# Early weights' low parts and second-half squares on GpSimd, scale and shift on ScalarE, later loads of x's second half

**Trace summary.** How to read it: one execution, slowest core, us unless ns; L and a number is a source line. 1 busy time by engine, 2 the same in 40 slices (tenths; PEclk the granted TensorE clock), 3 DMA queues, 4 the chain that set the end, 5 groups by cost and what they waited for, 6 DMA issues and landing times.

```text
span 287.8 us, 3820 instructions; the slowest of 8 cores (286.3 to 287.8 us)
## 1 busy us (share of the span) xinstructions
PE 274.3 (95%) x1497; PEld 219.3 (76%) x1497; DVE 164.7 (57%) x268; ACT 127.8 (44%) x220; POOL 7.1 (2%) x15
## 2 busy tenths in 40 slices
PE   6898989999999999999999999999999999999990
PEld 4466768888888888988988797889886777768660
DVE  1658999852879663366778895945641620200233
ACT  2745557552862455333645665544623622112211
POOL 2020000001000000000000000000000000000101
PEclk9979999999999999999999999999999999999998
DMA  6999999930017041553948543052004999920001
GB/s 160 299 326 309 302 347 337 326 121 0 2 5 214 2 165 54 192 102 114 290 137 301 191 176 147 0 221 73 2 0 130 302 304 306 396 97 0 2 0 73
DMA packets 12933, 46.96 MB, mean 163 GB/s; under 512 B 1615, under 2 KB 1743, under 8 KB 12400
## 3 DMA queue, kind: packets, MB, share of 16 engines
q1 hardware_dynamic: 12680, 46.46, 49.4%
q10 hardware_dynamic: 236, 0.27, 0.4%
HBM read 46.16 MB, written 0.56 MB: 162 GB/s over the span
## 4 chain that ended last, share of the span: by engine, by line
PE 64%; DVE 15%; issue 9%; ACT 5%; DMA 3%; POOL 1%; SPq 0%; POOLq 0%; ACTq 0%; DVEq 0%
PE pp L987 14%; PE pp L979 11%; PE z L987 7%; PE pp L1000 6%; PE z L990 6%; PE pp L990 4%; DMA x<-in_x 3%; PE pp L1149 3%; PE z L1185 3%; DVE p L838 3%; DVE ada_sb L713 2%; PE pp L948 2%; PE pp L1162 2%; PE z L1120 2%; PE z L1121 1%
## 5 line engine op out<-in xcount | busy, mean ns | idle before, releaser
L987 PE MATMUL pp<-h_hi,w_hi 128*128 128x512 f32 x96 | 35.9, 401 | 0.0
L987 PE MATMUL pp<-h_hi,w_lo 128*128 128x512 f32 x96 | 34.9, 390 | 0.0
L987 PE MATMUL pp<-h_lo,w_hi 128*128 128x512 f32 x96 | 34.8, 390 | 0.0
L979 PE MATMUL pp<-at_all,raw 128*128 128x448 f32 (+7 forms) x128 | 33.9, 412 | 0.0
L979 PEld LDWEIGHTS pp<-at_all,raw 128*128 128x128 f32 x128 | 21.3, 190 | 9.3 <-issue 6.1
L820 DVE TENSOR_TENSOR_SCAN keep<-keep,edge_bf 128x1024 f32<-128x1024 f32 x8 | 18.3, 2292 | 12.3 <-ACT keep L567 12.2
L763 DVE TENSOR_TENSOR kk<-pp,kk 64x512 fp32r<-64x512 f32 x24 | 16.5, 689 | 15.3 <-ACT kk L523 14.8
L1000 PEld LDWEIGHTS pp<-own,raw 128*128 128x128 f32 x192 | 22.5, 192 | 0.5
L1000 PE MATMUL pp<-own,raw 128*128 128x128 f32 x192 | 22.7, 275 | 0.0
L987 PEld LDWEIGHTS pp<-h_hi,w_lo 128*128 128x128 f32 x96 | 18.0, 188 | 3.9
L987 PEld LDWEIGHTS pp<-h_hi,w_hi 128*128 128x128 f32 x96 | 18.0, 188 | 3.5
(11 more groups left out here) (152 smaller groups left out, 504.3 us busy)
## 6 DMA issues: line engine op xcount, KB each, us to landing
raw<-in_pieces SPq DMA_DIRECT2D x44, 512.0 KB, 7.5
ada_sb<-in_ada SPq DMA_DIRECT2D x16, 512.0 KB, 10.3
wo<-in_wo SPq DMA_DIRECT2D x4, 1024.0 KB, 19.2
x<-in_x SPq DMA_DIRECT2D x7, 512.0 KB, 9.2
bias<-tv_dram SPq DMA_DIRECT2D x4, 512.0 KB, 7.1
wv<-in_wv SPq DMA_DIRECT2D x4, 512.0 KB, 6.9
x<-in_x SPq DMA_DIRECT2D x2, 256.0 KB, 9.5
gate_b<-in_bg SPq DMA_DIRECT2D x1, 512.0 KB, 16.9
```

The lines of the kernel that those rows point to most:

```text
L979: return t_.matmul(dst, plain(wg, k)[:, c0:c0 + P], attn, skip_group_check=True, **flags)
L987: return t_.matmul(banks[bank], ww[:, k, c0:c0 + P], hh[:, k, b * HALF:(b + 1) * HALF], skip_group_check=True, **flags)
```

**Old kernel.**

| what | value |
|---|---|
| time, median of 3 runs | 291.59 us (290.18 to 314.38) |
| the profiled execution's own time, and its span | 289.9 us, 287.8 us |
| first matmul of k-steps 1 to 7 | 28.07, 33.27, 39.11, 45.71, 52.31, 58.92, 65.53 us |
| first matmul of the unit behind them, last one of it | 71.36, 76.8 us |
| VectorE busy, 25 to 50 us; TensorE busy, 40 to 100 us | 24.80 of 25 us; all |
| DMA share, 15 to 60 us, and from 60 to 85 us | 0.93 to 1.00; under 0.05 |
| GpSimd busy, whole span | 7.1 us |
| TensorE's granted clock, 20 to 100 us | 1.00 |

**Task.**

```python
mod = jax.nn.silu(c) @ w_ada[l] + b_ada[l]
shift, scl, gate = jnp.split(mod, 3, axis=-1)
h = rmsnorm(x, norm_g[l]) * (1.0 + scl[:, None, :]) + shift[:, None, :]
proj = h @ w_in[l]                 # (1024, 1024) @ (1024, 4096), float32
...
y = jnp.concatenate([o_da * jax.nn.silu(g_da), o_sb * jax.nn.silu(g_sb)], axis=-1) @ w_out[l]
x = x + gate[:, None, :] * y       # o_da, o_sb: two kinds of causal attention over proj
```

**Change tried.** GpSimd subtracts the second of the two weight tiles of each early k-step (`we_lo`, 8 of 128x512) and adds the squares of x's second half into one tile (7 of 128x512). TensorE then sums only that tile (8 instructions for 64), behind all the k-steps. ScalarE makes shift and scale from the dot products (two operations of one column for each k-step). The loads of x's second half stand behind pieces 5, 6 and 7 (two) in the queue, which was behind 3 to 6; the squares follow k-steps 5, 6 and 7. The second half's normalizer is broadcast in the middle of the unit behind the k-steps, which was inside k-step 7.

```diff
-SQUARE_AFTER = {3: (0, 1), 4: (2, 3), 5: (4, 5), 6: (6, 7)}
+SQUARE_AFTER = {5: (0, 1), 6: (2, 3), 7: (4, 5, 6, 7)}
...
             for k in range(2, KT):
                 load_piece(k)
-                if k == 3:
-
+                if k + 1 < KT:
+                    load_ada(k + 1)
+                if k == 5:
                     sp.wait_ge(st_tv, 16)
                     sp.wait_ge(sum_done, 1)
-                if 3 <= k < 7:
-                    load_x1(k - 3)
-                if k + 1 < KT:
-                    load_ada(k + 1)
+                if k >= 5:
+                    load_x1(k - 5)
+            load_x1(3)
...
+            def add_squares(k):
+
+                if k == 0:
+                    return
+                pool.wait_ge(x_sq, KT + k + 1)
+                if k > 1:
+                    pool.wait_ge(x1_acc, k - 1)
+                g.tensor_tensor(acc, acc, squares[(k - 1) % 2], ALU.add).then_inc(x1_acc, 1)
+
+            rstd_x(0)
+            for k in range(KT):
+
+                pool.wait_ge(w_hi_ok, split_count(k))
+                r, hi, lo = raw_parts(k)[1]
+                g.tensor_tensor(lo, r, hi, ALU.subtract).then_inc(we_lo_ok, 1)
+                if k >= 5:
+                    add_squares(2 * (k - 5))
+                    add_squares(2 * (k - 5) + 1)
+            add_squares(6)
+            add_squares(7)
+            rstd_x(1)
...
+            def modulation(k):
+                act.wait_ge(ada_used, 2 * k + 2)
+                s.activation(shift_col[:, k:k + 1], mod_raw[:, k:k + 1], ACT.Identity, bias=bsh_col[:, k:k + 1]).then_inc(mod_ok, 1)
+                s.activation(a_col[:, k:k + 1], mod_raw[:, KT + k:KT + k + 1], ACT.Identity, bias=bg_col[:, k:k + 1],
+                             scale=g_col[:, k:k + 1]).then_inc(mod_ok, 1)
...
             def split_lo(p):
-                dve.wait_ge(w_hi_ok, split_count(p))
-                for r, hi, lo in raw_parts(p):
-                    v.tensor_tensor(lo, r, hi, ALU.subtract).then_inc(w_lo_ok, 1)
+                r, hi, lo = raw_parts(p)[0]
+                dve.wait_ge(w_hi_ok, split_count(p) - ops_of(p) + 1)
+                v.tensor_tensor(lo, r, hi, ALU.subtract).then_inc(w_lo_ok, 1)
...
-            def modulation(k):
-
+            def dots(k):
                 ada_dot(k, 0)
                 ada_dot(k, 1)
-                dve.wait_ge(ada_used, 2 * k + 2)
-                v.tensor_scalar(shift_col[:, k:k + 1], mod_raw[:, k:k + 1], bsh_col[:, k:k + 1], None, ALU.add).then_inc(mod_ok, 1)
-                v.tensor_scalar(a_col[:, k:k + 1], mod_raw[:, KT + k:KT + k + 1], b1_col[:, k:k + 1], g_col[:, k:k + 1],
-                                ALU.add, ALU.mult).then_inc(mod_ok, 1)
...
-            def second_sums(k):
-
-                if k == 0:
-                    pe.wait_ge(rstd_ok, 1)
-                pe.wait_ge(x_sq, KT + k + 1)
-                for j in range(4):
-                    mm = t_.matmul(sum_ps[:, 4 + j:5 + j], squares_1[k % 3][:, j * P:(j + 1) * P], ones_col,
-                                   start=k == 0 and j == 0, stop=k == KT - 1, skip_group_check=True)
-                mm.then_inc(x1_summed, 1)
+            def second_sums():
+                lo, hi = SUMS[1]
+                pe.wait_ge(x1_acc, KT - 1)
+                for j in range(lo, hi):
+                    mm = t_.matmul(sum_ps[:, j:j + 1], acc[:, (j - lo) * P:(j - lo + 1) * P], ones_col, start=j == lo, stop=j == hi - 1,
+                                   skip_group_check=True)
+                mm.then_inc(sum_done, 1)
...
-                    if k == KT - 1 and pas == 2:
-                        broadcast_rstd(1)
-                for j in SQUARE_AFTER.get(k, ()):
-                    second_sums(j)
+            second_sums()
...
-            unit_part(EARLY_UNITS, range(KT))
+            unit_part(EARLY_UNITS, range(KT), lambda: broadcast_rstd(1))
```

More of the change, by code:

```diff
@@ L145, in split_count, with low_count @@
     return sum(ops_of(i) for i in range(p + 1))
+def low_count(p):
+    return sum(ops_of(i) > 0 for i in range(p + 1))
 def width(j):
@@ L229, in layer_kernel @@
         neg_max, row_sum, inv_sum, scale_1 = cols[:, 104:112], cols[:, 112:120], cols[:, 120:128], cols[:, 128:132]
+        bg_col = cols[:, 132:140]
         sum_sq, ms_o, rs_o = cols[:, 132:139], cols[:, 139:144], cols[:, 144:149]
@@ L234, in layer_kernel @@
         squares = [sq[:, 0:HALF], sq[:, HALF:D], x1[:, KT - 2], x1[:, KT - 1]]
-        squares_1 = [sq[:, 0:HALF], sq[:, HALF:D], acc]
         oh_sb = x1[0:N_BUCKETS + 1, 4:6].rearrange("p k t -> p (k t)").bitcast(BF16)
@@ L259, in layer_kernel @@
         (sig_c, sc_ok, lam_dot_ok, lam_exp_ok, dve_chain, x_sq, x_acc, sum_done, ms_ok, rs_ok, bc_done, rstd_ok,
-         ada_used, cb_done, scb_ok, mod_ok, hx_ok, h_hi_ok, h_whole, h_lo_dve, x1_summed) = map(sem, (
+         ada_used, cb_done, scb_ok, mod_ok, hx_ok, h_hi_ok, h_whole, h_lo_dve, x1_acc) = map(sem, (
             "sig_c", "sc_ok", "lam_dot_ok", "lam_exp_ok", "dve_chain", "x_sq", "x_acc", "sum_done", "ms_ok", "rs_ok",
             "bc_done", "rstd_ok", "ada_used", "cb_done", "scb_ok", "mod_ok", "hx_ok", "h_hi_ok", "h_whole", "h_lo_dve",
-            "x1_summed"))
+            "x1_acc"))
+        we_lo_ok = sem("we_lo_ok")
         w_hi_ok, w_lo_ok, p_done, act_ev, dve_ev = map(sem, ("w_hi_ok", "w_lo_ok", "p_done", "act_ev", "dve_ev"))
@@ L304, in raw_used @@
             kind, g, _ = PIECES[p]
-            return {"T": (gate_acc_ok, g + 1), "R": (p_done, LAST_UNIT[g] + 1)}.get(kind, (w_lo_ok, split_count(p)))
+            return {"T": (gate_acc_ok, g + 1), "R": (p_done, LAST_UNIT[g] + 1)}.get(kind, (w_lo_ok, low_count(p)))
         def loads_of_place(p):
@@ L325, in load_piece @@
                     sp.wait_ge(*raw_used(BEFORE_IN_PLACE[p]))
+                    if BEFORE_IN_PLACE[p] < KT:
+                        sp.wait_ge(we_lo_ok, BEFORE_IN_PLACE[p] + 1)
                 if p == FIRST_IN[4]:
@@ L425, in rstd_x @@
                 g.tensor_tensor(rs_x[:, lo:hi], ms_x[:, lo:hi], half_col.to_broadcast([P, hi - lo]), ALU.pow).then_inc(rs_ok, 1)
-            for i in range(len(SUMS)):
-                rstd_x(i)
+            def add_squares(k):
[16 more added lines that the diff above has]
+            rstd_x(1)
             for i, (lo, hi) in enumerate(NORMS):
@@ L441, in _ @@
             s.activation(sc_col, c_col, ACT.Sigmoid).then_inc(sig_c, 1)
+            act.wait_ge(sc_ok, 4)
             def square(i):
@@ L454, in square @@
                     act.wait_ge(ld_x1[k // 2], 16)
-                    if k < 3:
+                    if k == 0:
                         act.wait_ge(sum_done, 1)
-                    else:
-                        act.wait_ge(x1_summed, k - 2)
-                    dst = squares_1[k % 3]
+                        act.wait_ge(x_acc, KT - 3)
+                    elif k >= 3:
+                        act.wait_ge(x1_acc, k - 2)
+                    dst = acc if k == 0 else squares[(k - 1) % 2]
                 s.activation(dst, (x0, x1)[half][:, k, :], ACT.Square).then_inc(x_sq, 1)
@@ L503, in _ @@
                     act.dma_start(lam_v, lam_in).then_inc(ld_lam, 16)
+                modulation(k)
                 h_high(k)
@@ L548, in split_at @@
                     split_hi(PIECE["L", wg, hf])
-            take_rstd(1)
             for u in range(3):
                 evacuate(u)
+            take_rstd(1)
             for i in range(KT, 2 * KT):
@@ L660, in _ @@
             dve.wait_ge(sc_ok, 3)
+            v.tensor_tensor(bg_col, b1_col, g_col, ALU.mult).then_inc(sc_ok, 1)
             def lambda_dots():
@@ L677, in mean_squares @@
                 lo, hi = SUMS[i]
-                dve.wait_ge(*((sum_done, 1), (x1_summed, KT))[i])
+                dve.wait_ge(sum_done, i + 1)
                 v.tensor_scalar(ms_x[:, lo:hi], sum_ps[:, lo:hi], 1.0 / D, EPS, ALU.mult, ALU.add).then_inc(ms_ok, 1)
@@ L740, in _ @@
             for k in range(KT):
-                modulation(k)
+                dots(k)
                 if k == 0:
@@ L749, in _ @@
                     h_scaled(k + 1)
-                else:
-                    mean_squares(1)
                 if k == 2:
@@ L794, in split_at @@
                     split_lo(PIECE["L", wg, hf])
+            mean_squares(1)
             dve.wait_ge(rstd_ok, 2)
+            dve.wait_ge(mod_ok, 2 * KT)
             for i in range(KT, 2 * KT):
@@ L803, in _ @@
             dve.wait_ge(h_lo_dve, 2 * KT)
-            dve.wait_ge(w_lo_ok, split_count(KT - 1))
+            dve.wait_ge(w_lo_ok, low_count(KT - 1))
+            dve.wait_ge(we_lo_ok, KT)
             v.tensor_tensor(own[:], h_hi[:, :, LEAD:S:CORES].bitcast(F32), h_lo[:, :, LEAD:S:CORES].bitcast(F32), ALU.add).then_inc(own_ok, 1)
@@ L1041, in _ @@
                     elif pas == 2:
-                        pe.wait_ge(w_lo_ok, split_count(k))
+                        pe.wait_ge(w_lo_ok, low_count(k))
+                        pe.wait_ge(we_lo_ok, k + 1)
```

(2 more changed lines are left out.)

**Effect.** The edit cost 7.1% of the run time.

The median went from 302.99 us (4 runs, 290.18 to 318.54) to 312.53 us (4 runs, 311.42 to 315.97); the ratio taken over comparable runs is 1.071, interval 1.060 to 1.082: slower. The profiled execution took 311.59 us, its slowest core's span is 309.8 us.

A forecast was written before the change was run, and what follows sets the result against it. The prediction took a 5.1 us step through VectorE's dots and ScalarE as the bound, over TensorE's 4.9. K-step 7 wins 5.1 us, the tail returns 2.6, 2.5 stay won: 289.0 us, range 285.5 to 294.5.

The forecast's parts named there:

- the rival: K-steps: GpSimd's subtraction or add holds back VectorE's two-tile operations, 1 to 2 us a step, ending at 295 us; four in ten.
- the two dots of a step: VectorE's two dot products in each k-step, taken as 2.3 us of the 5.1 us step.
- the front part: K-steps up to k-step 7: its start was to come 5.1 us earlier, at 60.4 us for 65.53.
- the step at 5.1 us: Each k-step: dots, scale and shift, high part, whole h, low part and hand-overs take 5.1 us, over TensorE's 4.9.
- k-step 7 at 60.4 us: Start of k-step 7: near 59 us after six steps of 5.1, or 60.4 with squares ahead of it on ScalarE.
- 2.6 us given back: Behind k-step 7: TensorE's 0 to 3 us wait for GpSimd's adds and 1 us around the broadcast, summed to 2.6 us.
- that load some 3 us earlier: Last early piece's load: two x loads, some 3 us, earlier in the queue, and so no bound.

**Why the prediction was wrong.**

I had forecast 289.0 us, 285.5 to 294.5, a small gain; the ratio came out at 1.071. What the change itself did is seen on cores at full clock, which went from 287.85 to 295.1 us: 7.3 us, of which GpSimd's subtractions, by holding up VectorE's dot products, make 6 (full-clock cores took 289.05 us with the subtractions back on VectorE). The rest of the ratio is that four to six cores in each of the four runs of the changed kernel were held at 0.81 of TensorE's clock, as cores of the kernel before often are. Without such cores the time would still have left my range: the slowest full-clock core of the profiled execution ended at 296.3 us, and a run takes some 1.8 us more than its slowest core (311.59 for 309.8), which makes 298 us, an estimate.

- **The main cause: GpSimd's subtractions hold up VectorE.** A GpSimd subtraction of two tiles, issued while VectorE works on operations that read two, makes the next of these longer, as if it waited for its turn: VectorE's second dot product of a k-step took 2.31 us instead of 1.22, and the step, whose chain runs through the dots, 6.46 us instead of 5.38. With the low parts on VectorE again, and all else as changed, full-clock cores took 289.05 us, 6 us less; a GpSimd subtraction whose result nobody uses brought it to 296.2 us, a fill of the same length that only writes to 291.15 us with the dots at 1.22 us. The Trainium skill, SBUF — State Buffer, under Who interferes with whom, says that a VectorE instruction with two SBUF inputs contends with a GpSimd instruction that reads SBUF and not with one that only writes it; the dots of the last two runs, 1693 and 1220 ns, agree. I had named this as the rival, with 295 us and four chances in ten, but my sum counted GpSimd's subtractions as free: the two dots of a step stood in it at 2.3 us, and they took 3.39. That is the step that failed.
- **Without that cost the front part comes near the forecast, in part by luck.** I had the step at 5.1 us, bound by dots, scale and shift on ScalarE, high part, whole h and low part, and k-step 7 at 60.4 us. With the low parts on VectorE core 2 has 5.38 us and 60.38 us; in the changed kernel itself it was 6.46 and 66.47 us. The missing 0.3 us a step are small sizes: scale and shift with their hand-over 0.7 us where I took 0.5, the low part 0.7 where I took 0.6. That 60.38 meets 60.4 is luck: I had reckoned from the slowest core, whose k-step 1 starts at 28.07 us, and core 2's starts at 26.8. From k-step 1 to 7 I had 32.1 us, and core 2 took 33.6 (32.8 to 33.8 on the eight cores), for 37.5 before; so k-step 7 came 3.9 us earlier on it (60.38 for 64.32), and not 5.1.
- **The tail was mis-sized.** I had 2.6 us given back between k-step 7 and the second half's products. On core 2 those lie 16.67 us apart, for 11.28 before: 5.4 us. It is made of a wait of 2.21 us for GpSimd's adds (1.3 us each, and 1.4 from one start to the next), 0.9 us of the sum itself, which before stood ahead of k-step 7, 0.3 us for the first low part of h, and 1.9 us of slower products at the 1.2 GHz level of the clock, which came right behind the wait (the unit and the broadcast took 8.2 us for 5.45 + 0.9). The last term I had not thought of. On the other three full-clock cores it came earlier, inside k-step 7, and cost nothing beyond the wait for the adds, which it shortened to between 0.6 and 0.8 us; there the tail lengthened by 3.8 us (15.1 for 11.28). With the low parts and the last four adds on VectorE the wait was down to 0.5 us and the clock did not fall, the distance was 13.3 us, and full-clock cores took 285.8 us, 1.5 under the kernel before (287.3 beside it); cores at 0.81 took 300.6 us for 308.0.
- **The loads were no bound in the changed kernel, but only because its steps were slow.** The last early piece's high part began at 59.80 us with no wait for its load. I had reckoned that load some 3 us earlier than before and so out of the way. With the low parts on VectorE every core's ScalarE waited for it, 0.5 to 2.3 us; the high part began 1.6 us earlier than in the kernel before (57.0 us for 58.6, medians of the eight cores), and on core 2 it put k-step 7 off by 0.9 us.
- **The range left out the clock.** It was made from executions with every core at full clock. In all four runs of the changed kernel, some cores held 0.81 of it for a long stretch and ended at 308 to 314 us. The kernel before shows the same in 13 of 14 other runs, with such cores at 307 to 318 us, so nothing here says that the change brought it. Between the two kernels such cores differ little (309.35 us for 310.75 and 308.0): TensorE's products alone would take 4.9 / 0.81 = 6.0 us a step there, an estimate, so most of the 6.46 us is covered (TensorE waits 0.3 to 0.7 us in a step on core 0, for 1.4 on core 2), and the sums that the change took off TensorE would be longer too. Why one core gets the 0.81 clock and another doesn't stays open.

Of the 7.3 us at full clock, then, 6 come from where the low parts are made and 1.2 (289.05 for 287.85) from a tail that takes back more than the front part wins: with the low parts on VectorE core 2 starts k-step 7 3.9 us earlier than the kernel before and the second half's products 1.5 us later.

**What to carry to other kernels.**

Before work is moved to GpSimd, look at what VectorE does meanwhile: if both read two tiles from SBUF, the moved operation can cost VectorE more than it takes off it. Here a subtraction of 0.6 us moved off VectorE cost it 1.09 us in the same step. A wait of TensorE can be paid twice, by its length and by a slower clock behind it (2.21 and 1.9 us on core 2; the slow stretch costs less where it falls ahead of another wait), so the last work ahead of such a wait belongs on the fastest engine that is free: 0.69 us an add on VectorE, 1.3 us on GpSimd. And a load that has slack while a step is slow can be the bound once the step is mended.

**What the runs showed of the hardware.**

- GpSimd's 128x512 float32 add took 1.3 us when VectorE was idle, and 1.4 us from one start to the next; its subtraction 1.46 us at its shortest (the unused one) and 1.88 us under VectorE's dots; VectorE's add of that size took 0.69 us. The Trainium skill, GPSIMD Engine Reference, under Performance versus the Vector engine, has 4497 ns for an add of 2048 elements; a quarter of it, an estimate, would be 1.1 us, less than any add here.
- The clock of single cores stood at 0.81 of full for long: core 0 of the kernel after had 0.81 from 100 to 180 us and 1.00 from 190 to 300 us, with TensorE at work in both. It came in pairs of cores (0 and 1, 6 and 7 in that run), while the other pair of each die never had it; in another run of the same kernel it was cores 0 to 5. The Trainium skill, TensorE: Matmul & The Clock Gate, under Seeing it yourself, describes a limit at 13/16 of the clock that takes the whole die; the level agrees, but the reach here was often two cores of a die and not all four.
- The granted clock also fell with no wait right ahead of it, which I had not expected: with TensorE summing squares on its own at 71.38 us (32 instructions of one column, no gap; core 0, GpSimd without the adds), it was 0.64 from 74 to 76 us and 0.50, the 1.2 GHz level, from 76 to 78 us. In the kernel before, 16 such instructions in a row on core 2 left it at 1.00. Behind waits of 2.2 to 2.5 us it fell in some places and not in others: on core 2 of the kernel after it was 0.50 from 28 to 30 us behind 2.50 us and at 76 to 78 us behind 2.21 us, and 1.00 behind the 2.27 us at 66.47 us.
